# Rotary embedding of a two-layer trunk: swapped partition blocks by DMA from SBUF to SBUF

## The edit

The signed swap matrix and its 16 products (8 a layer) are gone. The sign moves into the sine table. Each tile's four blocks of 32 partitions are instead copied pairwise swapped into a second buffer (`rq2[:, j % 2, 1]`, two of them) by four DMAs of 32 KB from SBUF to SBUF. They are issued on SyncE's queue, among the weight loads: swap j stands ahead of the load of unit 14+j, waits for the copy of unit 8+j, and from j = 2 on for rope j-2, whose buffer it takes. VectorE's rope j stands after step 11+j (before: 10+j) and reads the buffer instead of PSUM. One constant fewer is loaded.

```diff
+ROPE_0, ROPE_LAG = KD, 6
@@ ret_slots
-        if KD + 2 <= n < KD + 10:
-            out.append(("rope", j, ret_steps(l)[n - 2][0] - KD))
+        if ROPE_0 + 3 <= n < ROPE_0 + 11:
+            out.append(("rope", j, ret_steps(l)[n - 3][0] - KD))
             j += 1
@@ SyncE
+            def rope_swap(l, j):
+                n = ROPE_0 + j
+                t, to = kq[:, ret_steps(l)[n][0] - KD, 0:SEQ], rq2[:, j % 2, 1]
+                sp.wait_ge(in_copied, 4 + in0[l] + n + 1)
+                if j >= 2:
+                    sp.wait_ge(rope_done, 8 * l + j - 1)
+                q = DK // 4
+                for a in range(4):
+                    b = a ^ 1
+                    sp.dma_start(to[a * q:(a + 1) * q], t[b * q:(b + 1) * q]).then_inc(rope_swapped[j % 2], 16)
...
                 for n, (r, lo, hi) in enumerate(ret_steps(l)):
                     c0 = C_RG if r < KD else C_RK - KD * P if r < 12 else C_RQ - 12 * P
+                    if ROPE_0 + ROPE_LAG <= n < ROPE_0 + ROPE_LAG + 8:
+                        rope_swap(l, n - ROPE_0 - ROPE_LAG)
                     unit(u + n, rows(win, c0 + r * P, P))
                 for k in range(KD):
+                    if RET[l] + k < ROPE_0 + ROPE_LAG + 8:
+                        rope_swap(l, RET[l] + k - ROPE_0 - ROPE_LAG)
                     unit(AT["rv", l] + k, rows(win, C_RV, D, k, k + 1))
@@ VectorE
-            def rope(l, j, k, bank):
+            def rope(l, j, k):
                 t = kq[:, k, 0:SEQ]
-                dve.wait_ge(rope_mm, 8 * l + j + 1)
-                V.tensor_tensor(rq2[:, j % 2, 0], ps[:, bank, 0:SEQ], ropeS[:], ALU.mult)
+                dve.wait_ge(rope_swapped[j % 2], 16 * 4 * (4 * l + j // 2 + 1))
+                V.tensor_tensor(rq2[:, j % 2, 0], rq2[:, j % 2, 1], ropeS[:], ALU.mult)
                 link(V.tensor_tensor(t, t, ropeC[:], ALU.mult))
                 V.tensor_tensor(t, t, rq2[:, j % 2, 0], ALU.add).then_inc(rope_done, 1)
@@ TensorE
-                for m, slot in enumerate(slots):
-                    if m >= 4:
-                        before = slots[m - 4]
-                        if before[0] == "unit":
-                            pe.wait_ge(in_copied, c0 + 3 + before[1] + 1)
-                        else:
-                            pe.wait_ge(rope_done, 8 * l + before[1] + 1)
-                    if slot[0] == "rope":
-                        _, j, k = slot
-                        pe.wait_ge(in_copied, c0 + 3 + KD + j + 1)
-                        T.matmul(ps[:, B[m % 4], 0:SEQ], swap[:], kq[:, k, 0:SEQ], start=True, stop=True).then_inc(rope_mm, 1)
-                        continue
-                    _, n, r, lo, hi = slot
+                for n, (r, lo, hi) in enumerate(ret_steps(l)):
+                    if n >= 4:
+                        pe.wait_ge(in_copied, c0 + 3 + n - 3)
                     if n == X_UNITS:
                         pe.wait_ge(h_lo, pre0(i + 1))
-                    form_a(u + n, B[m % 4], src, hi, n0=lo)
+                    form_a(u + n, B[n % 4], src, hi, n0=lo)
```

More of the change, by code:

```diff
@@ L134, in trunk @@
         ident = sb("ident", [P, P])
-        swap = sb("swap", [P, P])
         ropeC = sb("ropeC", [P, SEQ])
@@ L237, in trunk @@
         rg_sig, rg_silu = sem("rg_sig"), sem("rg_silu")
-        rope_mm, rope_done = sem("rope_mm"), sem("rope_done")
+        rope_swapped, rope_done = [sem(f"rope_swapped{i}") for i in range(2)], sem("rope_done")
         dec_arg, dec_exp, dec_ready = sem("dec_arg"), sem("dec_exp"), sem("dec_ready")
@@ L363, in trunk @@
         f0 = [0, len(f_items[0])]
-        N_CONST = 9
+        N_CONST = 8
         SCORE_BANKS = (0, 1, 6)
@@ L684, in tables @@
             def tables(q):
-                if HEAD <= q < HEAD + 4:
-                    dst, name = ((swap, "k_swap"), (ropeC, "k_rope_c"), (ropeS, "k_rope_s"), (wmask, "k_wmask"))[q - HEAD]
+                if HEAD <= q < HEAD + 3:
+                    dst, name = ((ropeC, "k_rope_c"), (ropeS, "k_rope_s"), (wmask, "k_wmask"))[q - HEAD]
                     act.dma_start(dst[:], io[name]).then_inc(const_in, 16)
@@ L1414, in mixer @@
                 B = in_banks(i)
-                for n, slot in enumerate(ret_slots(l)):
-                    bank = B[n % 4]
+                for slot in ret_slots(l):
                     if slot[0] == "rope":
-                        rope(l, slot[1], slot[2], bank)
+                        rope(l, slot[1], slot[2])
                         continue
                     _, n, r, lo, hi = slot
+                    bank = B[n % 4]
                     if n == 0:
@@ L1911, in mixer @@
                 u = AT["ret_in", l]
-                B, slots = in_banks(i), ret_slots(l)
+                B = in_banks(i)
                 pe.wait_ge(h_lo, pre0(i) + LT)
-                for m, slot in enumerate(slots):
-                    if m >= 4:
-                        before = slots[m - 4]
-                        if before[0] == "unit":
-                            pe.wait_ge(in_copied, c0 + 3 + before[1] + 1)
-                        else:
-                            pe.wait_ge(rope_done, 8 * l + before[1] + 1)
-                    if slot[0] == "rope":
-                        _, j, k = slot
-                        pe.wait_ge(in_copied, c0 + 3 + KD + j + 1)
-                        T.matmul(ps[:, B[m % 4], 0:SEQ], swap[:], kq[:, k, 0:SEQ], start=True, stop=True).then_inc(rope_mm, 1)
-                        continue
-                    _, n, r, lo, hi = slot
+                for n, (r, lo, hi) in enumerate(ret_steps(l)):
+                    if n >= 4:
+                        pe.wait_ge(in_copied, c0 + 3 + n - 3)
                     if n == X_UNITS:
                         pe.wait_ge(h_lo, pre0(i + 1))
-                    form_a(u + n, B[m % 4], src, hi, n0=lo)
+                    form_a(u + n, B[n % 4], src, hi, n0=lo)
                     if n == 7:
@@ L2048, in constants @@
     k = {"k_ident": np.eye(P, dtype=f32)}
-    swap = np.zeros((P, P), f32)
     C, S = np.zeros((P, SEQ), f32), np.zeros((P, SEQ), f32)
@@ L2058, in constants @@
             C[rows], S[rows] = np.cos(ang), np.sin(ang)
[L2059 to L2063, removed]
+        S[half * 2 * q:half * 2 * q + q] *= -1
+    k["k_rope_c"], k["k_rope_s"] = C, S
     d = np.arange(P)
```

## What the kernel has to compute

```python
def axial_rope(x, row, col):
    def rot(xa, pos):
        half = xa.shape[-1] // 2
        freqs = ROPE_BASE ** (-jnp.arange(half, dtype=jnp.float32) / half)
        ang = pos.astype(jnp.float32)[:, None] * freqs[None, :]
        cos = jnp.cos(ang).astype(xa.dtype)
        sin = jnp.sin(ang).astype(xa.dtype)
        x1, x2 = xa[..., :half], xa[..., half:]
        return jnp.concatenate([x1 * cos - x2 * sin, x1 * sin + x2 * cos], axis=-1)
    h = x.shape[-1] // 2
    return jnp.concatenate([rot(x[..., :h], row), rot(x[..., h:], col)], axis=-1)

q_x = axial_rope(to_heads(rq_x, RET_HEADS, RET_DK).astype(f32) * RET_DK ** -0.5, row, col)
k_x = axial_rope(to_heads(rk_x, RET_HEADS, RET_DK).astype(f32), row, col)
```

## Where the time went without the edit

| | us |
|---|---|
| time, median of 3 | 2421.05 |
| time of the profiled execution: span | 2418.8 |
| TensorE matmul busy | 2355.4 (97%) |
| VectorE busy | 1605.8 (66%) |
| ScalarE busy | 930.8 (38%) |
| chain that ended last: TensorE / VectorE / ScalarE / DMA | 86% / 8% / 2% / 1% |
| DMA, mean | 164 GB/s |

### One profiled run, no edit

The page is one execution under the profiler, slowest core; times in us unless marked ns, Lnnn a source line. Parts: engine busy times, 40 slices in busy tenths (PEclk is TensorE's granted clock), DMA queues, the critical chain, the costliest instruction groups (busy, mean ns, idle before and its releaser), DMA issues.

```text
span 2418.8 us, 33009 instructions
## 1 busy us (share of the span) xinstructions
PE 2355.4 (97%) x13244; PEld 2039.7 (84%) x13244; DVE 1605.8 (66%) x2128; ACT 930.8 (38%) x1373; POOL 125.4 (5%) x158
## 2 busy tenths in 40 slices
PE   6999999999999999999999999999999999997998
PEld 3888988998877888898889888889889896997996
DVE  6667658855368545686666786666688556777656
ACT  2422346442126322352224463224554324443443
POOL 1000001100100000010000010000010010000000
PEclk8999999999999999999999999999999999998999
DMA  8555555652132444444455575455556243775763
GB/s 293 159 160 180 189 195 168 181 183 67 53 114 79 131 131 131 157 138 150 157 178 198 176 222 158 157 174 192 186 180 190 94 134 107 221 248 176 223 204 122
DMA packets 466444, 396.31 MB, mean 164 GB/s; under 512 B 34149, under 2 KB 418293, under 8 KB 466037
## 3 DMA queue, kind: packets, MB, share of 16 engines
q1 hardware_dynamic: 450704, 386.98, 50.3%
q10 hardware_dynamic: 15588, 7.23, 1.1%
HBM read 392.99 MB, written 1.17 MB: 163 GB/s over the span
## 4 chain that ended last, share of the span: by engine, by line
PE 86%; DVE 8%; ACT 2%; issue 2%; DMA 1%; ACTq 0%; POOL 0%; SPq 0%; DVEq 0%
PE ps L1549 26%; PE ps L1551 26%; PE ps L1550 26%; DVE wl L955 2%; PE ps L1809 1%; PE ps L1885 1%; PE ps L1864 1%; PE ps L1978 1%; DVE st L1023 1%; PE ps L1626 1%; ACT wh L568 1%; PE ps L1591 1%; DMA araw<-in_ada_w 1%; ACT tB L588 1%; PE ps L1790 1%
## 5 line engine op out<-in xcount | busy, mean ns | idle before, releaser
L955 DVE TENSOR_TENSOR wl<-raw,wh 128x1024 fp32r<-128x1024 f32 x560 | 681.2, 1220 | 601.8 <-ACT wh L568 600.6
L568 ACT ACTIVATE wh<-raw 128x1024 fp32r<-128x1024 f32 x560 | 592.3, 1059 | 1209.7 <-PE ps L1551 1150.1
L1549 PE MATMUL ps<-hh,wh 128*128 128x256 f32 (+1 forms) x2736 | 895.1, 327 | 16.2 <-DVE hl L1109 14.7
L1550 PE MATMUL ps<-hl,wh 128*128 128x256 f32 (+1 forms) x2736 | 886.8, 324 | 0.0
L1551 PE MATMUL ps<-hh,wl 128*128 128x256 f32 (+1 forms) x2736 | 886.7, 324 | 0.0
L1549 PEld LDWEIGHTS ps<-hh,wh 128*128 128x128 f32 x2736 | 523.1, 191 | 62.0 <-DVE hl L1109 10.5
L1550 PEld LDWEIGHTS ps<-hl,wh 128*128 128x128 f32 x2736 | 523.2, 191 | 41.6 <-issue 1.0
L1551 PEld LDWEIGHTS ps<-hh,wl 128*128 128x128 f32 x2736 | 522.8, 191 | 40.7
L970 DVE SCALAR_TENSOR_TENSOR acc<-araw,c,acc 128x1024 f32<-128x1024 f32 x210 | 258.9, 1279 | 47.5 <-DMA araw<-in_ada_w 46.1
L1549 PE MATMUL ps<-wh,stage_h_f 128*128 128x512 f32 x616 | 240.8, 391 | 2.0 <-DVE stage_l_f L1191 2.0
L1551 PE MATMUL ps<-wh,stage_l_f 128*128 128x512 f32 x616 | 239.8, 389 | 0.0
(11 more groups left out here) (185 smaller groups left out, 2259.6 us busy)
## 6 DMA issues: line engine op xcount, KB each, us to landing
raw<-in_ffa_w SPq DMA_DIRECT2D x204, 512.0 KB, 3.7
raw<-in_ffb_w SPq DMA_DIRECT2D x168, 512.0 KB, 4.2
raw<-in_mix_w_in SPq DMA_DIRECT2D x148, 512.0 KB, 4.0
araw<-in_ada_w SPq DMA_DIRECT2D x136, 512.0 KB, 4.9
raw<-in_ret_w_out SPq DMA_DIRECT2D x16, 512.0 KB, 4.4
raw<-in_na_fou_w_out SPq DMA_DIRECT2D x16, 512.0 KB, 4.0
raw<-in_mix_w_o SPq DMA_DIRECT2D x16, 512.0 KB, 3.4
raw<-in_ada_w SPq DMA_DIRECT2D x8, 512.0 KB, 4.9
```

Of the source, the lines that this page charges most:

```text
L568: A.activation(w_home(u)[0], raw[:, s, :], ACT.Copy).then_inc(w_rounded, 1)
L955: V.tensor_tensor(low, raw[:, s, :], f(high), ALU.subtract).then_inc(w_split, 1)
L1549: T.matmul(out, a[0], b[0], start=start, stop=False)
L1550: T.matmul(out, a[0], b[1], start=False, stop=False)
```

## On the chip

Run time went up by 3.6%.

| | before | after |
|---|---|---|
| time, median, us | 2421.05 | 2509.69 (2509.18 to 2510.50, 4 runs) |
| ratio to before, 95% interval | | 1.0365 (1.0353 to 1.0377) |
| span of the profiled execution, us | 2418.8 | 2508.1 |
| TensorE matmul busy, us | 2355.4 | 2365.4 |
| TensorE's share of the chain that ended last | 86% | 81% |

What follows compares the result with a forecast made beforehand. A closed loop of SyncE's queue, ScalarE and VectorE was to bound both stages, 8.4 us a turn against TensorE's 2.9; losses of some 23 and about 20 us made +43, slightly less: 2461 us, range 2438 to 2481.

Steps and rivals of the forecast that it cites:

- the products are worth little: On TensorE's path a rope product costs 0.43 us; removing all 16 gives back 6.9 us at most.
- the closed loop: Across SyncE's queue, ScalarE and VectorE: from j = 2 each swap waits for the rope behind a split; 8.4 us a turn.
- the issue of four small DMAs: On SyncE's queue, four small swaps take 0.7 us together, an estimate, beside 0.37 us for a 512 KB load.
- what stands around the turns: TensorE reached unit 21 about 29 us after rope 0 before; the layers lose some 23 and about 20 us.
- the clock: In TensorE's gaps, a granted clock that falls would push the time up; no size given.
- The other side: TensorE's three units ahead absorb the late loads, only the products' 6.9 us show: 2414 us; chance of faster 0.05.

## Looking back

### Why the prediction had the direction right and half the size

The forecast was 2461 us (2438 to 2481), 40 us slower than before; measured were 2509.69 us, 88.6 us slower.

**Main cause of the outcome.** The weight loads were put behind swaps (the DMAs that copy a tile's blocks from SBUF to SBUF) that wait for ropes (VectorE's three operations on a tile). One turn of the resulting loop (rope, four issues, load, cast, split, copy, rope) takes 10.4 us where TensorE needs 2.9 us for a unit, and each layer goes through it until the eighth swap is out. It was shown by moving the same swaps three loads later in the queue: the kernel took 2416.82 us instead of 2509.69. This is confirmed by the run that gave the swapped tiles four buffers instead of two, in which the wait for the rope before fell away with the queue's order unchanged: 2442.59 us.

**Right: the products are worth little.** The prediction gave the 16 removed swap-matrix products of TensorE at most 6.9 us. With the swaps three loads later, and so the loop gone, the kernel gained 4.1 us (2416.82, beside 2420.88 us of the kernel before on the same chip). Where the remaining 2.8 us went isn't settled.

**Right: the closed loop.** The prediction read it out of the diff: the swap waits for a rope, the next load stands behind the swap, and the next rope stands behind that load's split. Load, cast, split, and copy with rope were taken as 7.7 us and measured 7.9 (4.1, 1.06, 1.23 and 1.5). That a load might land quicker on an emptier queue, for which the forecast was put slightly lower, did not show: 4.1 us against 3.9 before.

**Wrong, the failed step: the issue of four small DMAs.** The prediction took 0.7 us for all four, 0.18 us each, half of the 0.37 us of a load of 512 KB after a pause; it called this an estimate and gave no row for it. They took 0.51 to 0.59 us each in the turns of the loop, 2.4 us together, so a turn was 10.4 us and not 8.4. With one DMA of the whole tile in place of the four (a kernel that leaves out the swap of the blocks), the turn was 8.44 us, the very length that was forecast, and the kernel took 2482.06 us: 27.6 us of the 88.6 are this term. A part of it falls before the first full turn: from the copy of unit 8 to the end of the rope of step 11 it was 9.5 us before the change, 15.0 us after (5.5 lost, where about 3 were forecast) and 11.9 us with one DMA per tile. Four times 0.37 us would have given 1.5 us and a turn of 9.2 us, still short. The better row was in the trace before: two loads, each right behind another DMA, held the queue for 0.60 and 0.58 us, and four times that is 2.3 to 2.4 us. The Trainium skill's page "DMA: Bandwidth & Descriptors", section "Issuing engines are not separate DMA queues", calls the sequencer's time to initiate a DMA usually small relative to the DMA. For these swaps the trace bears that out only in part: one issue took 0.59 us and its landing 1.8 us, a third of it, and four issues in a row took longer than one landing.

**Wrong, the rest: what stands around the turns.** With the forecast length of the turn (the kernel with one DMA per tile) the loss was still 61.0 us, not 43. In the first layer it was 27.5 us against 23 forecast. The prediction let TensorE reach unit 21 in the kernel before 29 us after the rope of step 11, nine units and their products later. It was 27.0 us:

```profile
490.78 0.28 PE L1549 MATMUL ps<-hh,wh 128*128 128x256 f32 x1
```

This is the first product of unit 21, and that rope's end is at 463.77; only eight units lie between. Another 2 us are the clock, below.

In the second layer the loss was 33.7 us against 20 forecast, and most of this miss has one place. The prediction let TensorE go on as soon as unit 21 was split. But there unit 20 already belongs to the next stage (`rv`, 1024 columns), which may fill its first and last tiles only when the last product of the stage has been copied out and all ropes are done. The timeline of TensorE in the changed kernel (with four DMAs):

```profile
1943.83 0.79 PE L1565 MATMUL ps<-wh,hh 128*128 128x512 f32 x1 [4.42 <-DVE wl L971]
...
1959.50 0.79 PE L1565 MATMUL ps<-wh,hh 128*128 128x512 f32 x1 [10.18 <-DVE kq L1450]
```

It does half of unit 20 and then waits 10.18 us for the last copy, which stands on VectorE behind two more splits and two ropes (the split of unit 21 ends at 1953.92, the last copy starts at 1959.03). The other half still has to follow, so unit 21 starts at 1963.92, 10.0 us after its split. With one DMA per tile it is the same: the split of unit 21 ends at 1924.14 and its first product starts at 1934.99, 10.9 us later, of the 13.7 us that this layer missed the forecast by.

**Right, but without a size: the clock.** The prediction said that a granted clock that falls in TensorE's gaps would add to the time. It fell. Here are the first product of unit 21 in the first layer of the changed kernel and then windows of TensorE around it (us, busy us, granted clock, share and GB/s of DMA):

```profile
530.71 0.58 PE L1565 MATMUL ps<-hh,wh 128*128 128x256 f32 x1 [5.38 <-DVE rgz L1450]
```

```profile
485.00:490.00 5.00, 0.00 (x0) 0.50 0.00 0
...
525.00:530.00 5.00, 0.33 (x2) 0.84 0.99 289
530.00:535.00 5.00, 4.29 (x20) 0.50 0.92 266
...
540.00:545.00 5.00, 5.00 (x44) 1.00 0.89 264
```

TensorE stood idle for 5.38 us before 530.71 and restarted at a clock of 0.50 (1.2 of 2.4 GHz); working without a gap it was back at 1.00 in the last window. Most of that is hidden, since the loop is longer than even a slow unit. It shows where TensorE sets the pace again: the 24 products of unit 21 in the first layer stand 0.213 us apart instead of 0.12, which makes 5.1 us instead of 2.9. So the clock adds about 2.2 us there. In the second layer the first 8 products after 1959.50 stand 0.43 us apart instead of 0.23, about 1.5 us.

**The other side.** The strongest way to a faster kernel was that the three units which lie split and ready ahead of TensorE would absorb the late loads. They could not: a turn takes 7.5 us longer than TensorE's unit (10.4 against 2.9), so a reserve of three units, 8.6 us, was gone after about one turn, and the loop repeats. With the swaps three loads later, where TensorE has 94% of the first layer's chain of waits (455 to 530 us), the kernel did end on that side, at 2416.82 us, near the 2414 us named for it.

### What to carry to other kernels

An in-order queue that carries a prefetch stream should hold nothing that waits for a recent step of the stream's consumer: write down for each entry what it waits for, and compare that with when the entry behind it is needed. If the wait is for the consumer's previous step, the prefetch is gone and every step pays the sum of the latencies. The cost is what that loop takes beyond the consumer's own step, times the number of turns. Moving the entries three loads later in the queue took it away here (92.9 us), one load later or four buffers instead of two about three quarters of it (68.3 and 67.1 us). Price the issue of DMAs in a row by their number, not by their bytes, and by a row of DMAs that are issued right behind each other, not by one that comes after a pause. Ask too what the stage behind waits for: a product that may start only after the last copy pays again.

### What the runs showed of the hardware that was not expected

- A DMA of 32 partitions by 1 KB from SBUF to SBUF held SyncE's queue for 0.51 us after a pause and 0.59 us right behind another; one of 128 partitions by 1 KB held it for 0.47 us after a pause.
- The pause decides more than the size: loads of 512 KB right behind a swap showed 0.58 us, and so did a load right behind a load in the kernel before (the next two took 1.42 and 1.50 us), against 0.37 us after a pause. No run shows why.
- The swaps landed 1.8 us after issue (the median), beside loads that took 4.1 us. The loads took hardly longer than before the change (3.9 us).
